# The Fourier branch's DFT over positions, folded twice, in a fused attention, Fourier and SwiGLU layer

### What is the reference?

```python
def fourier_mix(f):
    B, L = f.shape[0], f.shape[1]                    # L = 2048
    fg = f.reshape(B, L, N_FGROUPS, FGROUP_DIM).astype(jnp.float32)   # 4 groups of 128
    y = jnp.real(jnp.fft.fft2(fg, axes=(1, 3), norm='ortho'))
    return y.reshape(B, L, F_W).astype(f.dtype)

def merge_branches(attn, four, gate_logits, b_gate, w_attn_proj, w_fourier_proj, w_o):
    g_attn, g_four = jnp.split(jax.nn.sigmoid(gate_logits + b_gate), N_BRANCH, axis=-1)
    merged = g_attn * (attn @ w_attn_proj) + g_four * (fourier_mix(four) @ w_fourier_proj)
    return merged @ w_o
```

### What was edited?

Positions l and 2048-l have equal cosines and opposite sines, and even and odd output positions have a further symmetry about l = 1024. The new code keeps the Fourier channels in fp32, adds and subtracts the reversed halves twice on DVE, and has four inputs of 512 positions in place of one of 2048. Four 512x512 tables (2 MB in all, loaded once) then need 16 products for a channel group, 64 in all. The even and odd outputs and their mirror images are formed on DVE from four PSUM banks and written to YT with a stride of two, forwards and backwards; positions 512 and 1536 fold into one value that is handled by a product of one row. The fp32 buffers lie in the memory of attention's output, which holds weights and rotary tables during stage A.

```diff
-    dftl_d = din("dft_l", [16, 128, 4096], BF16)
+    dftl_d = din("dft_l", [4, 128, 2048], BF16)
 ...
     K.phase = "A2"
-    FT = sb(FY_O, BF16, (4, 2048))
+    FA = sb(FY_O, BF16, (4, 4, 512))
+    f32s = [sb(AT_O + i * 16 * KB, F32, (2048,)) for i in range(2)]
+    eos = [sb(AT_O + 8 * KB + i * 24 * KB, F32, (2, 1024)) for i in range(2)]
+    def rev(v, lo, n):
+        return sub(v, bass.AP(v.ap.tensor, v.ap[:, lo:lo + 1].offset, [list(v.ap.ap[0]), [-1, n]]))
     for fg in range(4):
+        fb = f32s[fg % 2]
+        eo = eos[fg % 2]
 ...
-            cp("act" if (fg + tb) % 2 else "dve", fdst, pf)
+            cp("act" if tb % 2 else "dve", rng(fb, fb.ap[:, tb * 512:(tb + 1) * 512], tb * 512, (tb + 1) * 512, 4), pf)
+        tt("dve", sub(ev, ev.ap[:, 1:1024]), sub(fb, fb.ap[:, 1:1024]), rev(fb, 2047, 1023), ALU.add)
+        tt("dve", sub(od, od.ap[:, 1:1024]), sub(fb, fb.ap[:, 1:1024]), rev(fb, 2047, 1023), ALU.subtract)
+        tt("dve", sub(far(0), FA.ap[:, fg, 0, 1:512]), sub(ev, ev.ap[:, 1:512]), rev(ev, 1023, 511), ALU.add)
+        tt("dve", sub(far(1), FA.ap[:, fg, 1, 1:512]), sub(ev, ev.ap[:, 1:512]), rev(ev, 1023, 511), ALU.subtract)
+        tt("dve", sub(far(2), FA.ap[:, fg, 2, 1:512]), sub(od, od.ap[:, 1:512]), rev(od, 1023, 511), ALU.subtract)
+        tt("dve", sub(far(3), FA.ap[:, fg, 3, 1:512]), sub(od, od.ap[:, 1:512]), rev(od, 1023, 511), ALU.add)
 ...
     K.phase = "C"
+    qsb = [sb(QM_O + 18 * KB + i * 4096, F32, (2, 512)) for i in range(2)]
+    tabs = [sb(KV_O + i * 4 * KB, BF16, (4, 512)) for i in range(4)]
+    for i in range(4):
+        load(tabs[i], dftl_d[i].rearrange("p (a b) -> p a b", a=4))
 ...
+    for fg in range(4):
+        for a in range(4):
+            b = next_bank()
+            pg = bank(b)
+            cs_a = sub(cs_t, cs_t.ap[:, (a // 2) * 128:(a // 2) * 128 + 128])
+            for lt in range(4):
+                mm(View(pg.ap[:, lt * 128:(lt + 1) * 128], "ps", pg.lo + lt * 512, pg.lo + (lt + 1) * 512),
+                   rng(FA, FA.ap[:, fg, a, lt * 128:(lt + 1) * 128], (fg * 4 + a) * 512, (fg * 4 + a + 1) * 512, 2),
+                   cs_a, True, True)
+            cp("act" if a % 2 else "dve", gd, pg)
 ...
+    for fg in range(4):
+        pp = [bank(next_bank()) for _ in range(4)]
+        px = bank(next_bank())
+        for a in (2, 3, 0, 1):
+            for lt in range(4):
+                mm(pp[a], ga(a, lt), sub(tabs[a], tabs[a].ap[:, lt, :]), lt == 0, a != 0 and lt == 3)
+            if a == 0:
+                mm(pp[a], gx, alt, False, True)
 ...
+        for h in range(2):
+            qh = rng(q2, q2.ap[:, h, :], h * 512, (h + 1) * 512, 4)
+            cp("act", qh, pp[2 + h])
+            tt("dve", sub(yv, y2[:, 0:512, h]), pp[h], qh, ALU.subtract)
+            if h == 0:
+                tt("dve", sub(yv, yrev(2046, 511)), sub(pp[0], pp[0].ap[:, 1:512]), sub(qh, q2.ap[:, 0, 1:512]), ALU.add)
+            else:
+                tt("dve", sub(yv, yrev(2047, 512)), pp[1], qh, ALU.add)
```

More of the change, by code:

```diff
@@ L296, in build @@
     cs_d = din("dft_cs", [128, 256], BF16)
-    dftl_d = din("dft_l", [16, 128, 4096], BF16)
+    dftl_d = din("dft_l", [4, 128, 2048], BF16)
+    alt_d = din("dft_alt", [1, 512], BF16)
+    altc_d = din("dft_altc", [128, 2], BF16)
     x1_d = nc.dram_tensor("x1_scratch", [S, D], F32, kind="Internal").ap()
@@ L471, in build @@
     GTf = sb(c_o, F32, (1024,)); c_o += 4096
+    fx_t = sb(c_o, BF16, (4, 1)); c_o += 32
     SMF = c_o
@@ L748, in build @@
     K.phase = "A2"
-    FT = sb(FY_O, BF16, (4, 2048))
+    FA = sb(FY_O, BF16, (4, 4, 512))
+    FX = fx_t
+    f32s = [sb(AT_O + i * 16 * KB, F32, (2048,)) for i in range(2)]
+    eos = [sb(AT_O + 8 * KB + i * 24 * KB, F32, (2, 1024)) for i in range(2)]
+    def rev(v, lo, n):
+        return sub(v, bass.AP(v.ap.tensor, v.ap[:, lo:lo + 1].offset, [list(v.ap.ap[0]), [-1, n]]))
     for fg in range(4):
+        fb = f32s[fg % 2]
+        eo = eos[fg % 2]
         for tb in range(4):
@@ L756, in build @@
                 mm(pf, sub(Wf, Wf.ap[:, k, fg * 128:(fg + 1) * 128]), rhs_all(k), k == 0, k == 7)
-            fdst = rng(FT, FT.ap[:, fg, tb * 512:(tb + 1) * 512], fg * 2048 + tb * 512, fg * 2048 + (tb + 1) * 512, 2)
-            cp("act" if (fg + tb) % 2 else "dve", fdst, pf)
-    if debug:
-        tap("FT", FT, BF16)
+            cp("act" if tb % 2 else "dve", rng(fb, fb.ap[:, tb * 512:(tb + 1) * 512], tb * 512, (tb + 1) * 512, 4), pf)
+        ev = sub(eo, eo.ap[:, 0, :])
+        od = sub(eo, eo.ap[:, 1, :])
+        tt("dve", sub(ev, ev.ap[:, 1:1024]), sub(fb, fb.ap[:, 1:1024]), rev(fb, 2047, 1023), ALU.add)
+        tt("dve", sub(od, od.ap[:, 1:1024]), sub(fb, fb.ap[:, 1:1024]), rev(fb, 2047, 1023), ALU.subtract)
+        far = lambda a: rng(FA, FA.ap[:, fg, a, :], (fg * 4 + a) * 512, (fg * 4 + a + 1) * 512, 2)
+        tt("dve", sub(far(0), FA.ap[:, fg, 0, 1:512]), sub(ev, ev.ap[:, 1:512]), rev(ev, 1023, 511), ALU.add)
+        tt("dve", sub(far(1), FA.ap[:, fg, 1, 1:512]), sub(ev, ev.ap[:, 1:512]), rev(ev, 1023, 511), ALU.subtract)
+        tt("dve", sub(far(2), FA.ap[:, fg, 2, 1:512]), sub(od, od.ap[:, 1:512]), rev(od, 1023, 511), ALU.subtract)
+        tt("dve", sub(far(3), FA.ap[:, fg, 3, 1:512]), sub(od, od.ap[:, 1:512]), rev(od, 1023, 511), ALU.add)
+        f0, f1 = sub(fb, fb.ap[:, 0:1]), sub(fb, fb.ap[:, 1024:1025])
+        tt("dve", sub(far(0), FA.ap[:, fg, 0, 0:1]), f0, f1, ALU.add)
+        tt("dve", sub(far(1), FA.ap[:, fg, 1, 0:1]), f0, f1, ALU.subtract)
+        cp("dve", sub(far(3), FA.ap[:, fg, 3, 0:1]), sub(od, od.ap[:, 512:513]))
+        memset("dve", sub(far(2), FA.ap[:, fg, 2, 0:1]), 0.0)
+        cp("dve", rng(FX, FX.ap[:, fg, :], fg, fg + 1, 2), sub(ev, ev.ap[:, 512:513]))
     K.phase = "B"
@@ L822, in build @@
     K.phase = "C"
-    G = sb(QM_O, BF16, (16, 4, 256))
+    G = sb(QM_O, BF16, (4, 4, 4, 128))
+    GX = sb(QM_O + 16 * KB, BF16, (4, 128), 0, 1)
     YT = sb(FY_O, BF16, (4, 2048))
-    for lt in range(NT):
-        for pr in range(2):
+    qsb = [sb(QM_O + 18 * KB + i * 4096, F32, (2, 512)) for i in range(2)]
+    tabs = [sb(KV_O + i * 4 * KB, BF16, (4, 512)) for i in range(4)]
+    alt = sb(KV_O + 16 * KB, BF16, (512,), 0, 1)
+    altc = sb(KV_O + 17 * KB, BF16, (2,))
+    for i in range(4):
+        load(tabs[i], dftl_d[i].rearrange("p (a b) -> p a b", a=4))
@@ L827, in build @@
+    load(alt, alt_d)
+    load(altc, altc_d)
+    for fg in range(4):
+        for a in range(4):
             b = next_bank()
             pg = bank(b)
[L829 to L856, removed]
+            cs_a = sub(cs_t, cs_t.ap[:, (a // 2) * 128:(a // 2) * 128 + 128])
@@ new lines, in build @@
+            for lt in range(4):
+                mm(View(pg.ap[:, lt * 128:(lt + 1) * 128], "ps", pg.lo + lt * 512, pg.lo + (lt + 1) * 512),
+                   rng(FA, FA.ap[:, fg, a, lt * 128:(lt + 1) * 128], (fg * 4 + a) * 512, (fg * 4 + a + 1) * 512, 2),
+                   cs_a, True, True)
+            gd = rng(G, G.ap[:, fg, a, :, :].rearrange("p a c -> p (a c)"), (fg * 4 + a) * 512, (fg * 4 + a + 1) * 512, 2)
+            cp("act" if a % 2 else "dve", gd, pg)
+        pgx = bank(next_bank())
@@ new lines, in build @@
+        mm(sub(pgx, pgx.ap[0:1, 0:128]), rng(FX, FX.ap[:, fg, :], fg, fg + 1, 2), sub(cs_t, cs_t.ap[:, 0:128]), True, True)
+        cp("dve", rng(GX, GX.ap[:, fg, :], fg * 128, fg * 128 + 128, 2), sub(pgx, pgx.ap[0:1, 0:128]))
+    for fg in range(4):
+        pp = [bank(next_bank()) for _ in range(4)]
+        px = bank(next_bank())
+        ga = lambda a, lt: rng(G, G.ap[:, fg, a, lt, :], (fg * 4 + a) * 512, (fg * 4 + a + 1) * 512, 2)
+        gx = rng(GX, GX.ap[:, fg, :], fg * 128, fg * 128 + 128, 2)
+        for a in (2, 3, 0, 1):
[3 more added lines that the diff above has]
+                mm(pp[a], gx, alt, False, True)
+        for lt in range(4):
+            mm(sub(px, px.ap[:, 0:1]), ga(0, lt), sub(altc, altc.ap[:, 0:1]), lt == 0, False)
+        mm(sub(px, px.ap[:, 0:1]), gx, sub(alt, alt.ap[:, 0:1]), False, True)
+        yv = rng(YT, YT.ap[:, fg, :], fg * 2048, (fg + 1) * 2048, 2)
+        y2 = YT.ap[:, fg, :].rearrange("p (n two) -> p n two", two=2)
+        yrev = lambda lo, n: bass.AP(YT.ap.tensor, YT.ap[:, fg, lo:lo + 1].offset, [list(YT.ap.ap[0]), [-2, n]])
+        q2 = qsb[fg % 2]
+        for h in range(2):
[6 more added lines that the diff above has]
+                tt("dve", sub(yv, yrev(2047, 512)), pp[1], qh, ALU.add)
+        cp("dve", sub(yv, YT.ap[:, fg, 1024:1025]), sub(px, px.ap[:, 0:1]))
@@ L1062, in _consts @@
     _CONST["dft_cs"] = (np.concatenate([np.cos(a), np.sin(a)], 1) / 512.0).astype(np.float32).astype(bf)
[L1063 to L1071, removed]
+    l = np.arange(512)
+    l3 = np.where(l == 0, 512, l)
+    ke, ko = 2 * l, 2 * l + 1
+    turn = lambda a, b: 2.0 * np.pi * ((a[:, None] * b[None, :]) % S) / float(S)
+    four = [np.cos(turn(l, ke)), np.cos(turn(l, ko)), np.sin(turn(l, ke)), np.sin(turn(l3, ko))]
```

(5 more changed lines are left out.)

### What does the profiler show before the change?

How to read it: one execution, slowest core, us unless ns; L and a number is a source line. 1 busy time by engine, 2 the same in 40 slices (tenths; PEclk the granted TensorE clock), 3 DMA queues, 4 the chain that set the end, 5 groups by cost and what they waited for, 6 DMA issues and landing times.

```text
span 1768.2 us, 25789 instructions; the slowest of 8 cores (1756.6 to 1768.2 us)
## 1 busy us (share of the span) xinstructions
PE 1534.9 (87%) x7432; PEld 596.5 (34%) x7432; DVE 720.0 (41%) x942; ACT 929.6 (53%) x1478; POOL 36.3 (2%) x51
## 2 busy tenths in 40 slices
PE   0566669999999999999998999935789999999997
PEld 0222233222222222223443444412344444444443
DVE  2277783655645546556101333303422121122434
ACT  2587765999999999998001222203971111112111
POOL 1000000000000000000001000010000000000000
PEclk9899999999999999999999999967999999999999
DMA  9811100000000000004546222098576122112322
GB/s 190 139 48 37 48 1 1 1 1 1 1 1 24 1 1 1 1 1 89 162 149 90 29 27 29 1 186 159 191 154 120 25 48 49 25 24 72 119 107 84
DMA packets 50138, 107.91 MB, mean 61 GB/s; under 512 B 3280, under 2 KB 34128, under 8 KB 46288
## 3 DMA queue, kind: packets, MB, share of 16 engines
q0 software_dynamic: 34160, 43.52, 16.8%
q1 hardware_dynamic: 15840, 62.74, 10.5%
HBM read 132.99 MB, written 16.78 MB: 85 GB/s over the span
## 4 chain that ended last, share of the span: by engine, by line
PE 75%; DMA 8%; DVE 7%; ACT 4%; issue 4%; DVEq 0%; POOL 0%; ACTq 0%; another core or an unknown queue 0%; POOLq 0%; SPq 0%
PE PS L351 75%; DMA SB<-w_ada 6%; ACT SB L375 4%; DVE SB L379 4%; DVE SB L409 2%; DMA SB<-w_ap 1%; DMA x_scratch<-SB 1%; DVE SB L418 1%; PE PS L355 0%; DVE SB L403 0%; DMA SB<-x 0%; DVEq L254 0%; POOL SB L262 0%; ACTq L254 0%
## 5 line engine op out<-in xcount | busy, mean ns | idle before, releaser
L351 PE MATMUL PS<-SB 128*128 128x512 bf16 (+2 forms) x6960 | 1506.5, 376 | 175.4 <-DMA SB<-w_ada 67.0
L351 PEld LDWEIGHTS PS<-SB 128*128 128x128 bf16 (+1 forms) x6960 | 565.4, 98 | 1092.8 <-issue 613.9
L375 ACT ACTIVATE SB<-PS 128x1024 bf16<-128x1024 f32 (+2 forms) x714 | 607.0, 1004 | 257.9 <-PE PS L351 256.3
L379 DVE TENSOR_TENSOR SB<-PS,SB 128x512 f32<-128x512 f32 (+3 forms) x274 | 174.1, 662 | 584.3 <-PE PS L351 560.9
L375 ACT ACTIVATE SB<-SB 128x8 f32<-128x8 f32 (+3 forms) x285 | 144.6, 508 | 225.2 <-DVE SB L379 200.9
L375 ACT ACTIVATE SB<-PS,SB 128x128 bf16<-128x128 bf16 (+1 forms) x336 | 145.2, 520 | 197.0 <-PE PS L351 154.1
L379 DVE TENSOR_TENSOR SB<-SB 128x512 f32<-128x512 f32 (+6 forms) x432 | 218.1, 521 | 47.3 <-DMA SB<-x 10.9
L415 DVE RECIPROCAL SB<-SB 64x512 f32<-64x512 f32 x64 | 214.2, 3347 | 4.2
L409 DVE COPY SB<-PS 128x1024 f32<-128x1024 f32 x32 | 39.2, 1225 | 232.4 <-PE PS L351 232.4
L408 ACT CAST SB<-PS 128x512 bf16<-128x512 f32 (+1 forms) x50 | 24.4, 522 | 122.7 <-PE PS L351 116.6
L355 PE MATMUL PS<-SB 128*128 128x128 bf16 x472 | 41.0, 231 | 47.6 <-ACT SB L375 29.0
(11 more groups left out here) (9 smaller groups left out, 17.5 us busy)
## 6 DMA issues: line engine op xcount, KB each, us to landing
SB<-x SPq DMA_DIRECT2D x32, 512.0 KB, 3.9
SB<-dft_l SPq DMA_DIRECT2D x16, 1024.0 KB, 5.0
SB<-w_ada POOLq DMA_DIRECT2D x12, 1024.0 KB, 20.2
SB<-w_gu POOLq DMA_DIRECT2D x11, 1024.0 KB, 7.9
x_scratch<-SB SPq DMA_DIRECT2D x16, 512.0 KB, 4.8
SB<-x_scratch SPq DMA_DIRECT2D x16, 512.0 KB, 3.4
out<-SB SPq DMA_DIRECT2D x16, 512.0 KB, 2.6
SB<-w_dn POOLq DMA_DIRECT2D x2, 2816.0 KB, 34.0
```

The costliest lines, as they stand in the source:

```text
L351: return K.op("pe", lambda h: h.matmul(out.ap, lhsT=lhsT.ap, rhs=rhs.ap, start=start, stop=stop), reads=[lhsT, rhs], writes=[out], cost=12 ...
L375: return K.op("act", lambda h: h.activation(out=out.ap, in_=in_.ap, func=func, **kw), reads=reads, writes=writes, cost=ecost("act", in_))
L379: return K.op(eng, lambda h: h.tensor_tensor(out=out.ap, in0=a.ap, in1=b.ap, op=op), reads=[a, b], writes=[out], cost=(1600.0 if op == ALU ...
```

### How long did it take before?

| What | Value |
|---|---|
| Time, median of 3 runs | 1771.02 us (1770.73 to 1772.36) |
| The profiled execution | 1771.03 us, span 1768.2 us on its slowest core |
| Spans of the 8 cores | 1756.6 to 1768.2 us |
| PE busy | 1534.9 us, 87% of the span, 7432 matmuls |
| DVE busy, ACT busy | 720.0 us (41%), 929.6 us (53%) |
| Chain that ended last | PE 75%, DMA 8%, DVE 7%, ACT 4%, issue 4% |
| RECIPROCAL on DVE in attention, 64x512 | 64 of them, mean 3347 ns |
| Cast PSUM to bf16, 128x512 | DVE mean 687 ns, ACT mean 522 ns over its group |
| Loads of the DFT tables | 16 of 1024 KB, median 5.0 us from issue to landing |

### Faster or slower?

The edit saved 5.6% of the run time.

| Kernel | Time, median | Range | Ratio to before, 95% interval |
|---|---|---|---|
| Before | 1771.69 us (4 runs) | 1770.73 to 1773.37 | |
| Changed | 1674.13 us | 1671.44 to 1674.29 | 0.9444 [0.9428, 0.9460] |

The change takes off 97.6 us. Now and then an execution of any of these kernels, the kernel before included, runs with one die disturbed; ratios, ranges and the times of the experiments leave those out, and only the median of the changed kernel in this table still has one (of five executions) in it. The profile after is of an execution that took 1671.44 us; its spans are 1653.5 to 1670.1 us, and the slowest is core 6 (before it was core 7).

A forecast was written before the change was run, and what follows sets the result against it. TensorE was taken as the bound in the DFT over positions (stage C). From 1771 us, the next stage's earlier start took off 89 us and the later end of stage A2 added 4: about 1686 us, range 1673 to 1702 us.

The forecast's parts named there:

- TensorE had 448 products less: DFT over positions, table step: 64 products in place of 512, 0.214 us each, removing 96 us of TensorE work.
- the channel step: Products of the DFT besides the table step: forecast to keep about the same size.
- DVE's new work in stage C: DFT over positions: DVE has some 25 us, TensorE needs about 20 us; TensorE's work there ends at about 853 us.
- the terms that I named: DVE in the DFT over positions: 8 casts at 0.6 us, 16 combinations at 0.69 us, attention's last reciprocals 6.7 us.
- When the next stage starts: Projections behind the DFT: effective start about 864 us instead of 953 us, 89 us earlier, after waiting for weights.
- the clock would fall as before and a little longer: Behind the wait for the projections' weights: granted clock falls similarly to the earlier 0.86, a little longer.
- The folds: Stage A2, before attention: about 20 us of DVE work, mostly hidden in idle time; stage ends 3 to 4 us later.
- the two fp32 buffers: Stage A2 waits for two fp32 buffers and should end 3 to 4 us later.
- The slower side: Projections behind the DFT at 1.2 GHz: some 230 us of products double, about 1915 us; chance of slower 0.015.

### Why was the forecast right, and where its sum was off?

**The main cause: TensorE had 448 products less.** TensorE was busy without a gap in the DFT over positions, a product of 128x512 took 0.2159 us (27.63 us for 128), and the change removed 448 of 512: 96.7 us. The stretch from the end of attention to the end of the projections behind the DFT shrank from 315.7 to 219.0 us, by just 96.7 us on the mean of eight cores. That the two agree to a tenth is partly luck: the channel step in front of it lost 2.9 us of TensorE's time, and small products that came with the change added 2.8 us. With the 448 products put back into the changed kernel, nothing else touched, it took 1768.2 us, 0.9983 of the kernel before. Leaving out 13 of the 16 MB of table loads of the kernel before changed nothing (0.9997). I had let the channel step keep its size; its products have half the columns now, 4.9 us in all for 68 where it was 7.8 us for 64. The Trainium skill, in "TensorE: Matmul & The Clock Gate", section "Wait — 56ns, not 53.3ns?", gives 215.7 ns from start to start for 512 columns at 2.4 GHz; the trace agrees with 215.9 ns.

**That DVE's new work in stage C hides: right.** I put DVE at 25 us in stage C (the terms that I named add up to 22.6 us) and TensorE's end of stage C at about 853 us. On the slowest core DVE was busy for 25.5 us between 829 and 860 us, and stage C ended at 855.97 us. Its last four table products stood, in the fixed order, behind products of the next stage that waited 2.14 us for weights until 852.60 us, and DVE had freed their PSUM bank at 852.52 us: the two were nearly level. On five of the other cores TensorE waited 0.8 to 0.9 us for a combination on DVE, so not quite all of it hides. With three tables moved out of the memory of these weights stage C ended at 854.7 us on the slowest core. Without folds and combinations the stretch of stages C and D was 1.0 us shorter on average, about what those waits are, and the whole time was the same (0.9443 against 0.9444 of the kernel before).

**When the next stage starts: the term that was mis-sized.** I forecast that the projections behind the DFT would start at about 864 us, 89 us earlier than before: stage C ends at 853 us, and the last of the first weights, issued behind the last product that reads the table under it, takes some 12 us. The mechanism was there: that load was issued at 850.64 us, took 11.01 us, and released TensorE at 861.78 us. But for the kernel before I had taken off the work of the next stage that TensorE did ahead of the release (about 7 us), and for the changed kernel hardly any of it (853 and 12 are 865). Counted alike, with 0.2159 us for each of its products ahead of the release, it is 27 products (5.8 us) ahead of 960.07 us before and 16 (3.5 us) ahead of 861.78 us now. The stage then starts 124.4 us behind the last attention copy before (954.2 - 829.8) and 28.0 us behind it now (858.3 - 830.3): 96.4 us earlier and not 89. This is 7 of the 12 us by which 1686 missed 1674.1, and 3 are the folds, below. Both went to the same side, and the measured time lies only 1 us inside the lower end of the range.

**What the wait itself costs, before and after: near each other, and only in part measured.** With the tables moved out of the memory of the next weights, the stretch of stages C and D took 212.1 us on each core, 6.9 us less than in the changed kernel on average. On the slowest core it was 10.0 us (222.2 against 212.2): 6.93 us of waits, and 2.9 us of slow clock behind them. In the kernel before, the same two on its slowest core were 7.3 us and 1.6 us. So, on the two slowest cores, the hole cost about 1 us more with the change, while on the mean of eight cores TensorE's waits of over 0.3 us in this stretch added up to 5.7 us before and 4.2 us after. The kernel before with its weights out of the way of the tables was not run. With the 448 products put back into the changed kernel the stretch is only 2.5 us longer than 212.1 + 96.7 us, though the same weights lie under the same tables; so the hole can't be taken to cost the same in any two of these kernels. That the clock would fall as before and a little longer was right: behind the last wait 8 products followed at 1.2 GHz before (3.4 us, some 0.43 us apart) and 14 now (5.9 us).

**The folds: forecast 4 us, measured 0.8 us.** They are 20 us of DVE work, as the sum had it (DVE was busy for 741.0 us with them and 721.5 us without). From the end of stage A to the first attention copy the kernel took 62.3 us before, 63.1 us with the folds, and 62.3 us with the folds alone taken out; with folds and combinations out it took 63.0 us, so even the 0.8 us is hardly more than the spread. More of stage A2's products now run inside attention's first slice: on the slowest core 16 of the 128 start behind attention's first, where it was 4. From the last norm tile to the first exponential it is 36.8 us now and was 44.2 us, and from there to the first copy 26.4 us where it was 18.1 us. DVE was still idle for 8.48 us before that copy. I had let the two fp32 buffers hold TensorE up, and in sum they hardly did. With the folds doubled, 7.8 of the 19 added us were exposed, so the slack was real but nearly spent. The length of one fold operation was as forecast: 1.23 us for 1023 elements read in reverse order. The Trainium skill, in "VectorE: DVE Perf Modes", section "The TRN2 errata — SBUF-src ops pay a fixed extra latency per instruction", gives (N+151)/0.96 for an fp32 tensor_tensor add of N elements, measured there at 512 and 2048 elements; an estimate from it for 1023 elements is 1223 ns, and the trace agrees with 1212 to 1226 ns, reversed operand included.

**The slower side**, 1.2 GHz through the whole next stage, did not come: the granted clock was back at 1.00 in the window from 870 us.

**What I did not forecast:** the stretch behind the projections, up to the FFN's first weight reload, was 2.2 us shorter (180.6 to 178.4 us). The kernels of the experiments, with the same code there, lie between 178.4 and 181.6 us, so I take this for the spread between executions; the cause is not shown.

### What carries over to other kernels?

Where one engine is busy without a gap and the others are idle beside it, trading its work for theirs can pay at the full rate: here 96.7 us of TensorE for 21 us more on DVE, of which about 1 us showed. Ask how much idle time the helper engine has at that very place, since the second 19 us of folds already cost 8. When a stage shrinks, keep the account of its edges alike before and after, work that runs ahead of a wait included, and look which stage each product belongs to that stands behind a wait, for here the last products of the old stage stood behind products of the next. Look also whether the next stage's weights lie under the shorter stage's buffers, for moving three tables out of their way was worth another 6.9 us.

### What did the runs show of the hardware?

Reading one operand of an fp32 tensor_tensor on DVE backwards (a step of -1) showed no cost: 0.68 us for 511 elements with a reversed operand and a bf16 output, against 0.69 us for 512 elements in forward order, and 1.21 to 1.23 us for 1023 elements. With no load to wait for, the stretch of stages C and D took the same time on eight cores within 0.1 us (212.1 to 212.2), while with waits for loads it spread by 8 us (214.2 to 222.2): the spread between the cores came with the waits for loads. Short holes brought TensorE to 1.2 GHz: on the slowest core waits of 2.14, 0.92 and 3.87 us within 12 us, with 14 products then running 0.43 us apart, and on core 1 of the same execution waits of 0.89 and 2.38 us, with 1.3 us of products between them, followed by 13 products at that distance. In the kernel before, on core 0, three waits of 0.75, 2.41 and 0.70 us were followed by products 0.216 us apart, at a granted clock of 1.00.
